# Matrix-memory mixer: two matmuls of ones per head in place of four, two adds on VectorE, and sample parts zero-padded to 128 rows

## What was changed

For each head VectorE adds the scores of keys 0 to 127 and 128 to 255 for the 128 queries that see both, and adds the samples' scores to `a_nq`. `a_nq` is now a part of a new tile `a_sum`, so that these 160 columns are one operand. The matmuls against `ones` become two, of 128 and 160 columns. The samples' parts of `a_prob`, `a_vt` and `a_kw`, and `in_batch`, have 128 rows in the matmuls that read them; the rows from 32 (96 for `in_batch`) are zeroed once, ahead of the first head. TensorE and ScalarE wait for that once.

```diff
-        in_batch = sb("in_batch", [3 * TS, NB])
+        in_batch = sb("in_batch", [P, NB])
-            a_nq = sb("a_nq", [P, TS], F32, st)
+            a_sum = sb("a_sum", [P, P + TS], F32, st)
+        a_nq = a_sum[:, P:P + TS]
...
# TensorE, a_mix
                 if j == 1:
+                    pe.wait_ge(a_padded, 1)
...
-                        mm(ps[:, M0 + e, TP:T], a_vt[0:TS, 2, ec], a_prob[0:TS, TP + P:SC], False, False)
-                    mm(ps[:, M2, 0:TP], ones[:], a_prob[:, 0:TP], True, False)
-                    mm(ps[:, M2, P:TP], ones[:], a_prob[:, TP:TP + P], False, False)
-                    mm(ps[:, M2, TP:T], ones[0:TS, :], a_prob[0:TS, TP + P:SC], False, False)
-                    mm(ps[:, M2, TP:T], ones[:], a_nq[:], False, True)
+                        mm(ps[:, M0 + e, TP:T], a_vt[:, 2, ec], a_prob[:, TP + P:SC], False, False)
+                    wait(pe, a_summed, u.plus(1))
+                    mm(ps[:, M2, 0:P], ones[:], a_prob[:, 0:P])
+                    mm(ps[:, M2, P:T], ones[:], a_sum[:])
...
-                    mm(ps[:, M3, A_DV + 1:A_DV + 1 + NB], a_kw[0:TS, 2, :], in_batch[0:TS, :])
+                    mm(ps[:, M3, A_DV + 1:A_DV + 1 + NB], a_kw[:, 2, :], in_batch[:])
...
# ScalarE, a_mix, j == 1
+                    act.wait_ge(a_padded, 1)
...
# VectorE, once
+            V.memset(in_batch[3 * TS:P, :], 0.0)
+            V.memset(a_vt[:, 2, 0:A_DV], 0.0)
             V.memset(a_vt[:, :, A_DV:A_DV + 1], 1.0)
             V.memset(a_dec[:], 0.0)
+            V.memset(a_prob[:, TP + P:SC], 0.0)
+            V.memset(a_kw[:, 2, :], 0.0).then_inc(a_padded, 1)
...
# VectorE, a_mix, j == 1
                     TT(a_prob[0:TS, TP + P:SC], ps[0:TS, M0, TP + P:SC], a_dec[0:TS, TP + P:SC], ALU.mult).then_inc(a_probs, 1)
+                    wait(dve, a_probs, u.plus(1))
+                    TT(a_sum[:, 0:P], a_prob[:, P:TP], a_prob[:, TP:TP + P], ALU.add)
+                    TT(a_nq[0:TS, :], a_nq[0:TS, :], a_prob[0:TS, TP + P:SC], ALU.add).then_inc(a_summed, 1)
```

More of the change, by code:

```diff
@@ L310, in trunk @@
         picks_ready = sem("picks_ready")
+        a_summed, a_padded = sem("a_summed"), sem("a_padded")
         a_cp_out, a_nm_out, a_steps, a_otanh, a_klow, a_yraw, a_ysr, ga_high, ga_low = map(sem, (
@@ L346, in trunk @@
         CONSTS = [(mean_mat, "mean_mat"), (a_small, "a_small"), (seg_keep, "seg_keep"), (seg_drop, "seg_drop"),
-                  (ident, "ident"), (future, "future"), (ones, "ones"), (in_batch, "in_batch"), (head_ident, "head_ident")]
+                  (ident, "ident"), (future, "future"), (ones, "ones"), (in_batch[0:3 * TS], "in_batch"), (head_ident, "head_ident")]
         LATE = [(f_conv, "f_conv"), (b_conv, "b_conv"), (b_normw, "b_normw"), (b_skip, "b_skip"), (b_small, "b_small")]
@@ L1325, in a_mix @@
                     a_link(u, 2, TT(a_qm[:, :, 0:SL], by_batch(q), by_batch(a_wi[:]), ALU.mult))
-                    TT(by_batch(a_nq[:]), a_qm[:, :, 0:SL], a_n[:, h, :].unsqueeze(2).to_broadcast([P, NB, SL]), ALU.mult)
+                    TT(by_batch(a_nq), a_qm[:, :, 0:SL], a_n[:, h, :].unsqueeze(2).to_broadcast([P, NB, SL]), ALU.mult)
                     wait(dve, a_dexp, u.plus(1))
@@ L1799, in a_mix @@
                     G.tensor_tensor(a_vm[:], a_v3[:].bitcast(F32).unsqueeze(1).to_broadcast([3 * TS, NB, A_DV]),
-                                    in_batch[:].unsqueeze(2).to_broadcast([3 * TS, NB, A_DV]), ALU.mult).then_inc(a_vmask, 1)
+                                    in_batch[0:3 * TS, :].unsqueeze(2).to_broadcast([3 * TS, NB, A_DV]), ALU.mult).then_inc(a_vmask, 1)
                 if j == 5:
@@ L1912, in b_mix @@
                     G.tensor_tensor(b_bm[:], b_b3[:].bitcast(F32).unsqueeze(1).to_broadcast([3 * TS, NB, P]),
-                                    in_batch[:].unsqueeze(2).to_broadcast([3 * TS, NB, P]), ALU.mult).then_inc(b_bmask, 1)
+                                    in_batch[0:3 * TS, :].unsqueeze(2).to_broadcast([3 * TS, NB, P]), ALU.mult).then_inc(b_bmask, 1)
                 if j in (2, 4, 6, 8):
```

## The program it belongs to

```python
b = jnp.cumsum(fc, axis=-1)
logD = jnp.where(causal, b[..., :, None] - b[..., None, :] + ic[..., None, :], -jnp.inf)
inter = b + m[..., None]
m_t = jnp.maximum(inter, jnp.max(logD, axis=-1))
Dm = jnp.exp(logD - m_t[..., None])
w_inter = jnp.exp(inter - m_t)
s = jnp.einsum('bhtd,bhsd->bhts', qc, kc) * Dm
num = w_inter[..., None] * jnp.einsum('bhtd,bhde->bhte', qc, C) + jnp.einsum('bhts,bhse->bhte', s, vc)
den = w_inter * jnp.einsum('bhtd,bhd->bht', qc, n) + jnp.sum(s, axis=-1)
h = num / jnp.maximum(jnp.abs(den), jnp.exp(-m_t))[..., None]
...
C_new = decay[..., None, None] * C + jnp.einsum('bhs,bhsd,bhse->bhde', w_state, kc, vc)
n_new = decay[..., None] * n + jnp.einsum('bhs,bhsd->bhd', w_state, kc)
```

## Where the time went without the edit

| | |
|---|---|
| median time | 3090.68 us |
| profiled execution, its own time | 3090.28 us |
| its span | 3088.7 us |
| TensorE busy | 3051.0 us (99%) |
| VectorE busy | 2170.7 us (70%) |
| ScalarE busy | 1459.5 us (47%) |
| chain that ended last | TensorE 98%, VectorE 1% |
| mean granted TensorE clock | 0.996 |

### One profiled run, no edit

One profiled execution on the slowest core, in us unless ns is written; L12 is line 12 of the kernel. 1 busy time (PEld: TensorE's weight loads), 2 busy tenths in 40 slices (PEclk: granted clock), 3 DMA queues, 4 the chain that ended last, 5 costly groups with the idle time before them and its releaser, 6 DMA issues.

```text
span 3088.7 us, 63917 instructions
## 1 busy us (share of the span) xinstructions
PE 3051.0 (99%) x23198; PEld 2997.0 (97%) x23198; DVE 2170.7 (70%) x3593; ACT 1459.5 (47%) x2238; POOL 569.9 (18%) x1140
## 2 busy tenths in 40 slices
PE   7999999999999999999999999999999999999998
PEld 7999999999999999999999999999999999999998
DVE  7666667777546777568999888787777764677754
ACT  5333435444434444455555455444554443444443
POOL 2111112111000111112444323234311100011110
PEclk9999999999999999999999999999999999999999
DMA  6454545444445444554555655565444444544454
GB/s 218 157 194 152 194 155 172 167 163 166 156 162 180 163 163 157 170 184 173 212 207 218 223 199 197 204 208 207 170 164 163 163 152 165 175 165 165 158 171 143
DMA packets 92419, 545.95 MB, mean 177 GB/s; under 512 B 11801, under 2 KB 12641, under 8 KB 45169
## 3 DMA queue, kind: packets, MB, share of 16 engines
q1 hardware_dynamic: 73456, 469.34, 44.2%
q0 software_dynamic: 18816, 74.62, 6.5%
HBM read 510.92 MB, written 32.99 MB: 176 GB/s over the span
## 4 chain that ended last, share of the span: by engine, by line
PE 98%; DVE 1%; ACT 0%; DMA 0%; issue 0%; DVEq 0%; SPq 0%; ACTq 0%
PE ps L443 31%; PE ps L445 30%; PE ps L444 30%; PE ps L452 6%; PE ps L473 1%; DVE hn_lo L1198 0%; DMA x<-x_in 0%; DVE x L1725 0%; DVE rstd L1190 0%; DVE w_lo L1169 0%; DVE w_lo L1241 0%; ACT L795 0%; DVE sumsq L1645 0%; DVE a_rows L1275 0%; DVE b_io L1650 0%
## 5 line engine op out<-in xcount | busy, mean ns | idle before, releaser
L443 PE MATMUL ps<-hn_hi,w_hi 128*128 128x288 f32 x4896 | 1461.4, 298 | 18.5 <-DVE hn_lo L1198 11.8
L444 PE MATMUL ps<-hn_lo,w_hi 128*128 128x288 f32 x4896 | 1446.1, 295 | 0.0
L445 PE MATMUL ps<-hn_hi,w_lo 128*128 128x288 f32 x4896 | 1441.5, 294 | 0.0
L1169 DVE TENSOR_TENSOR w_lo<-w_raw,w_hi 128x1024 fp32r<-128x1024 f32 x960 | 1121.6, 1179 | 391.2 <-ACT w_hi L786 294.4
L443 PEld LDWEIGHTS ps<-hn_hi,w_hi 128*128 128x128 f32 x4896 | 919.3, 188 | 28.5 <-issue 22.6
L445 PEld LDWEIGHTS ps<-hn_hi,w_lo 128*128 128x128 f32 x4896 | 923.8, 189 | 0.0
L444 PEld LDWEIGHTS ps<-hn_lo,w_hi 128*128 128x128 f32 x4896 | 921.5, 188 | 1.2
L786 ACT ACTIVATE w_hi<-w_raw 128x1024 fp32r<-128x1024 f32 x480 | 508.1, 1059 | 552.8 <-PE ps L445 524.7
L791 ACT ACTIVATE w_hi<-w_raw 128x1024 fp32r<-128x1024 f32 (+1 forms) x480 | 444.6, 926 | 491.8 <-PE ps L445 477.7
L445 PE MATMUL ps<-act_hi,w_lo 128*128 128x288 f32 x1408 | 417.4, 296 | 0.0
L443 PE MATMUL ps<-act_hi,w_hi 128*128 128x288 f32 x1408 | 416.1, 296 | 0.0
(11 more groups left out here) (290 smaller groups left out, 3212.7 us busy)
## 6 DMA issues: line engine op xcount, KB each, us to landing
w_raw<-wf_up_in SPq DMA_DIRECT2D x176, 1024.0 KB, 4.8
w_raw<-wf_down_in SPq DMA_DIRECT2D x128, 704.0 KB, 4.1
w_raw<-wb_in_in SPq DMA_DIRECT2D x80, 1024.0 KB, 5.0
w_raw<-wa_in_in SPq DMA_DIRECT2D x47, 1024.0 KB, 4.9
w_raw<-wb_out_in SPq DMA_DIRECT2D x32, 1024.0 KB, 5.0
w_raw<-wa_out_in SPq DMA_DIRECT2D x16, 1024.0 KB, 4.8
b_sT<-b_sT_in POOLq DMA_DIRECT2D x32, 512.0 KB, 4.7
b_s<-b_s_in POOLq DMA_DIRECT2D x32, 512.0 KB, 3.8
```

Source lines behind the costliest of these rows:

```text
L443: nc.tensor.matmul(out, w_hi[:, s, col], hi[:, t, :], start=first and k == 0, stop=False)
L444: nc.tensor.matmul(out, w_hi[:, s, col], lo[:, t, :], start=False, stop=False)
L445: m = nc.tensor.matmul(out, w_lo[:, s, col], hi[:, t, :], start=False, stop=end)
L1169: TT(w_lo[:, s, cols], w_raw[:, s, cols], w_hi[:, s, cols].bitcast(F32), ALU.subtract).then_inc(w_low, 1)
```

## Expected

The prediction took TensorE to bound the kernel; fewer columns against ones saved 0.62 us a head, 5.0 us over eight heads, with padding near nothing and VectorE's work not reaching the end: 3085.7 us, between 3083.2 and 3089.5.

## Timing with the edit

| | before | after |
|---|---|---|
| median time | 3090.33 us (five runs, 3089.15 to 3092.55) | 3076.45 us (five runs, 3075.63 to 3076.82) |
| span of the profiled execution | 3088.7 us | 3074.0 us |
| TensorE busy | 3051.0 us | 3038.3 us |
| VectorE busy | 2170.7 us | 2171.0 us |

The account below looks back on a forecast made before the run.

Parts of the forecast that it names:

- TensorE bounds the kernel, and time cut from its queue comes off one for one.: Eight heads on TensorE: 98% of the chain that ended last is its own work, so cuts there shorten the end equally.
- VectorE's adds and the memsets do not reach the end.: VectorE: two adds a head near 0.5 us within a 0.64 us wait, memsets some 0.7 us ahead of a 1.27 us gap.
- The sums save 5.0 us.: Matmuls of ones on TensorE: two in place of four save 0.62 us a head, 5.0 us over eight heads.
- The block of four matmuls of ones: Per head on TensorE, four matmuls against ones with 448 columns in all, priced at 1.43 us.
- the new pair: The two matmuls against ones left per head, of 128 and 160 columns, priced at 0.81 us.
- the line of price against columns: Price of a TensorE matmul, from 0.22 us at 32 columns and 0.48 us at 192: 0.17 us plus 1.6 ns a column.
- "I expect little from their 128 rows; 0 to 40 ns for each of 24 matmuls left, likeliest near nothing.": Padding of the samples' operands to 128 rows on TensorE: columns unchanged, so 0 to 40 ns a matmul, likeliest near nothing.

## Looking back

### Why the prediction was wrong

The main cause of the measured 13.9 us is the padding to 128 rows: it takes away stops of TensorE. In each of eight heads four short matmuls on 32 rows stood between matmuls on 128 rows, and each time TensorE lost time on the way in and on the way out, 0.30 us for the pair of steps: 4 x 0.30 x 8 = 9.6 us. With the padding alone, and VectorE adding nothing, the kernel took 3081.58 us against 3090.56 us, 9.0 us less, and its profiled span was 9.7 us shorter. The adds on VectorE, which leave two matmuls against ones where there were four, bring another 5.1 us on top of it (3076.45 us); done alone they bring 6.8 us (3083.72 us), as one of the four stops goes with the matmul that they save.

The Trainium skill, TensorEngine Tiling (Array Packing), Key Properties, says that a change of the tiling mode drains TensorE; under Available Configurations it lists 32 and 64 rows as modes beside the full 128. The runs agree as far as they go: 0.30 us for the pair of steps to 32 rows, the same for 64, and no such loss in the step from 128 to 96 rows. That the stop is this drain no run here shows.

Step by step:

- *TensorE bounds the kernel, and time cut from its queue comes off one for one.* Right. The two stretches of a head that changed, the scores against the values with the sums over ones, and the update of the state, became 1.82 us shorter, 14.6 us over eight heads, and the spans differ by 14.7 us.
- *VectorE's adds and the memsets do not reach the end.* Right. The adds, done 0.41 us after the end of the operation before them, sit in a wait of 0.64 us for ScalarE, of which 0.23 us are left; the memsets sit in a gap of 1.27 us, of which 0.59 us are left. TensorE waited for no other engine in the eight heads, before or after.
- *The sums save 5.0 us.* On top of the padding they save 5.1 us, but that the two numbers are so near is luck, since two prices behind the 5.0 us were off. The block of four matmuls of ones was taken at its 1.43 us, in which 0.30 us is a stop; the new pair was put at 0.81 us and takes 0.57 us. Both errors come from one place: the line of price against columns was drawn through the block with its stop and gave the stop to the columns. With 0.30 us taken out, the same line gives some 0.59 us for the pair (an estimate from the same rows).
- *"I expect little from their 128 rows; 0 to 40 ns for each of 24 matmuls left, likeliest near nothing."* This is the step that failed. Each was worth 0.30 us, 7.2 us for the 24 (with the sums in both kernels and these matmuls on 32 rows it took 3083.72 us, on 128 rows 3076.45 us). The reason given was that a triple of matmuls (256, 128 and 32 columns) against the values takes 1.18 us, the same as a triple of ones. But all three triples held a 32-row matmul, so the comparison could not show its price. Two rows of the same trace could: the matmul of `in_batch`, 8 columns on 32 rows, took 106.41 - 106.09 = 0.32 us in the kernel before, while a `fold` matmul of 32 columns on 128 rows took 0.22 us; and the weight loads of 32 rows had idle time before them (1.9 us over 32 loads), those of `fold` had none.

That it is the step between row counts, and not a slow 32-row matmul, was shown by moving the three 32-row matmuls of one piece next to each other, with nothing else changed: 4.0 us less (ratio 0.9987, 0.9978 to 0.9997), 0.61 us a head in the traces for two pairs of steps. That a smaller padding will not do was shown with 64 rows in three of the four matmuls (the fourth is gone with the sums): 3083.69 us, against 3083.72 us with 32 rows and 3076.45 us with 128. What passes inside the array during the stop no run here shows.

### What to carry to other kernels

Before a short matmul is priced by its columns, look at its rows and those of its neighbours: where TensorE is the bound, an isolated matmul on 32 or 64 rows between matmuls on 128 rows cost 0.30 us more here than one whose operands were padded with zeros, once, to 128 rows. This was measured on plain float32 matmuls of 8 and 32 columns; other types and sizes were not tried. If padding is not possible, place such matmuls next to one another, so that the steps are paid once: with three in a row in place of one by one the kernel took 4.0 us less. And price a part from a comparison in which the suspected cost is present on one side only.

### What the runs showed of the hardware that was not expected

- A load of weights takes about the same time with 32, 64 and 128 rows (183, 185 and 192 ns on average). The cost of a step in row count can't be read from durations either: in the view of groups a 32-column matmul against `a_vt` is recorded with 282 ns on 32 rows and 236 ns on 128, 0.05 us apart, where the starts show 0.30 us. And the matmul side shows no idle time at all (0.0 us for these groups), so TensorE counts as busy through the stop.
- 96 rows do not stop TensorE as 64 do: after the change `in_batch` on 128 rows is followed by `a_vm` on 96 rows after 104.27 - 104.13 = 0.14 us, where it was 0.32 us when `in_batch` had 32 rows and 0.31 us when it had 64.
- Few columns of weights may stop it as well. The score block, whose third matmul has a stationary operand (the one that is loaded as weights) of 32 columns, is untouched by the change and shows the same 1.0 us of idle time before and after. The view of groups by form, weight loads between 60 and 440 us, kernel before:

```profile
L473 PEld LDWEIGHTS ps<-ident,a_io 128*32 128x32 f32 x24 | 2.3, 96 | 0.0
L452 PEld LDWEIGHTS ps<-a_io 128*32 128x32 f32 x16 | 1.1, 108 | 1.0
```

The 32-column loads of the score matmuls wait 1.0 us over eight heads, 1.0 / 8 = 0.12 us per matmul and so the same as with 32 rows, while those of the transposes wait for nothing. That the cause is the same was not tested, nor whether that time can be won back.
